# A transformer layer's expert part: the second pair's gate-up in four other PSUM banks, and one more 16 KB load place that is used once

**Profiler page.** The page is one execution under the profiler, slowest core; times in us unless marked ns, Lnnn a source line. Parts: engine busy times, 40 slices in busy tenths (PEclk is TensorE's granted clock), DMA queues, the critical chain, the costliest instruction groups (busy, mean ns, idle before and its releaser), DMA issues.

```text
span 1270.9 us, 14351 instructions
## 1 busy us (share of the span) xinstructions
PE 1186.6 (93%) x5911; PEld 647.5 (51%) x5911; DVE 305.4 (24%) x556; ACT 134.6 (11%) x269; POOL 0.5 (0%) x5
## 2 busy tenths in 40 slices
PE   9999999999999999989898989898998889898978
PEld 7877777888743434434342424343443424343433
DVE  2144221412302403213030303121121303030313
ACT  2233311101200000101010000000010101000000
POOL 0000000000000000000000000000000000000000
PEclk9999999999999899999999999999999999999999
DMA  9722322326699999999999999999999999999995
GB/s 380 321 95 87 118 100 100 133 85 267 244 389 392 431 407 428 428 426 427 428 429 429 429 429 428 429 429 428 429 429 427 428 428 429 429 429 428 429 427 223
DMA packets 36577, 446.36 MB, mean 351 GB/s; under 512 B 4000, under 2 KB 5152, under 8 KB 5568
## 3 DMA queue, kind: packets, MB, share of 16 engines
q1 hardware_dynamic: 35920, 443.63, 83.4%
q10 hardware_dynamic: 624, 2.25, 0.4%
HBM read 444.81 MB, written 1.05 MB: 351 GB/s over the span
## 4 chain that ended last, share of the span: by engine, by line
PE 66%; DMA 29%; issue 2%; DVE 2%; SPq 0%; ACT 0%; DVEq 0%; ACTq 0%
DMA ring<-in_w_down 29%; PE ps L475 20%; PE ps L747 18%; PE ps L769 11%; PE ps L713 5%; PE ps L790 3%; PE ps L736 3%; DVE arena L1319 1%; PE ps L551 1%; PE ps L756 1%; PE ps L549 0%; SPq L409 0%; PE ps L764 0%; PE ps L531 0%; PE ps L588 0%
## 5 line engine op out<-in xcount | busy, mean ns | idle before, releaser
L747 PE MATMUL ps<-ring,arena 128*64 128x512 f32 x1424 | 426.5, 614 | 34.2 <-DMA ring<-in_w_gate_up 34.2
L475 PE MATMUL ps<-arena,ring 128*128 128x256 f32 (+1 forms) x1184 | 268.4, 383 | 1.1 <-DVE arena L1203 1.1
L747 PEld LDWEIGHTS ps<-ring,arena 128*64 128x64 f32 x1424 | 138.0, 141 | 218.3 <-issue 218.3
L475 PEld LDWEIGHTS ps<-arena,ring 128*128 128x128 f32 x1184 | 221.0, 189 | 40.2 <-issue 7.9
L769 PE MATMUL ps<-ring,arena 128*64 128x512 f32 x768 | 230.6, 601 | 10.3 <-DMA ring<-in_w_down 10.3
L747 PE MATMUL ps<-arena 128*64 128x512 f32 x464 | 205.2, 594 | 5.8 <-DMA ring<-in_w_gate_up 5.7
L769 PE MATMUL ps<-arena 128*64 128x512 f32 x256 | 117.1, 611 | 19.5 <-DMA ring<-in_w_down 19.5
L1302 DVE COPY arena<-ps 128x1024 f32<-128x1024 f32 x16 | 19.6, 1224 | 416.2 <-PE ps L747 413.8
L769 PEld LDWEIGHTS ps<-ring,arena 128*64 128x64 f32 x768 | 75.4, 138 | 77.0 <-issue 77.0
L747 PEld LDWEIGHTS ps<-arena 128*64 128x64 f32 x464 | 61.2, 136 | 97.6 <-issue 89.5
L769 PEld LDWEIGHTS ps<-arena 128*64 128x64 f32 x256 | 34.7, 140 | 92.7 <-issue 75.1
(11 more groups left out here) (189 smaller groups left out, 532.0 us busy)
## 6 DMA issues: line engine op xcount, KB each, us to landing
ring<-in_w_gate_up SPq DMA_DIRECT2D x96, 2048.0 KB, 27.7
ring<-in_w_down SPq DMA_DIRECT2D x46, 2048.0 KB, 26.1
arena<-in_w_gate_up SPq DMA_DIRECT2D x32, 2048.0 KB, 26.9
ring<-in_mix_w SPq DMA_DIRECT2D x37, 1024.0 KB, 4.9
arena<-in_w_down SPq DMA_DIRECT2D x16, 2048.0 KB, 21.8
ring<-in_w_down SPq DMA_DIRECT2D x4, 1024.0 KB, 27.7
arena<-in_consts ACTq DMA_DIRECT2D x1, 1424.0 KB, 12.1
arena<-in_xT SPq DMA_DIRECT2D x2, 544.0 KB, 4.5
```

Source lines behind the costliest of these rows:

```text
L475: last = mm(ps[:, PROJ + half, 0:rhs.shape[-1]], w[:, k, half * P:(half + 1) * P], rhs, start=(k == 0), stop=(k == KC - 1))
L747: last = mm(ps[half, GATE + b], columns[:, j, half], w[x][:, at:at + 512], start=(j == 0), stop=(j == 7))
```

**Starting point.**

- time, median of 3 runs: 1272.59 us
- time of the profiled execution: 1272.79 us
- its span: 1270.9 us
- TensorE busy: 1186.6 us, 93% of the span
- VectorE busy: 305.4 us, 24%
- ScalarE busy: 134.6 us, 11%
- moved by DMA: 446.36 MB, 351 GB/s in the mean
- the chain that ended last: TensorE 66%, DMA 29%, issue 2%, VectorE 2%

**Reference program.**

```python
logits = (t @ w_router + b_router).astype(jnp.float32)
top_logit, top_idx = lax.top_k(logits, TOP_K)
top_w = jax.nn.softmax(top_logit, axis=-1)
...
gu = xb @ w_gate_up[e] + b_gate_up[e]          # (rows, 1024) @ (1024, 2048)
gate, up = jnp.split(gu, 2, axis=-1)
gate = jnp.minimum(gate, SWIGLU_LIMIT)
up = jnp.clip(up, -SWIGLU_LIMIT, SWIGLU_LIMIT)
act = (up + 1.0) * gate * jax.nn.sigmoid(SWIGLU_ALPHA * gate)
return act @ w_down[e] + b_down[e]             # (rows, 1024) @ (1024, 1024)
```

**Modification.**

- Unit 6 of the first pair gets a place of its own, used once. It is cut in three (8 KB, 4 KB and 4 KB a partition) and lies in `r_rv` (3072 columns) and `r_gate` (1024 columns). To free it, `hit` of the routing moves from `r_gate` to `root`. The loads after it each take the place one step earlier in the round (`+ 6` in place of `+ 7`), and the waits of the second set of loads are changed to suit.
- Gate-up of the second pair accumulates in banks 4 to 7. The first pair's transposes write to banks 0 to 3 and come after the second pair's first two gate-up units, not ahead of them.
- Down of the first pair writes banks 4 and 5, and so waits for both raw copies of the second pair.
- The product with `b_down` comes after down of the first pair, not ahead of it. VectorE and ScalarE have their first round written out in the new order: `add_up(0)`, which reads that product, stands after `hidden(1, ...)`.

```diff
-        hit = r_gate[:, 0:2 * TOPK * EXPERTS].rearrange("p (t r e) -> p t r e", t=2, r=TOPK)
+        hit = root[:, 0:2 * TOPK * EXPERTS].rearrange("p (t r e) -> p t r e", t=2, r=TOPK)
...
+        def split_place(x, lo, hi):
+            at = 2048 * x + lo
+            return r_rv[:, at:at + hi - lo] if at < 3072 else r_gate[:, at - 3072:at - 3072 + hi - lo]
...
             if j == 4:
                 return spare[1], spare_landed[1], 16
-            dst, arrived = homes[j if j < 4 else j - 1]
+            dst, arrived = homes[{0: 0, 1: 1, 2: 2, 3: 3, 5: 4, 7: 5}[j]]
...
-                turn_no = 12 * m + q + 7
+                turn_no = 12 * m + q + 6
...
             def first_units():
-                for j in range(8):
+                for j in (0, 1, 2, 3, 4, 5, 7):
...
-                        sp.wait_ge(proj_done, 2 * min(NU, 33 + 2 * (j - 5) + 1))
+                        sp.wait_ge(proj_done, 2 * (33 + (j - 5) + 1))
...
             def second_units():
                 for q in range(12):
                     if q == 0:
+                        sp.wait_ge(proj_done, 2 * NU)
+                    elif q == 1:
+                        sp.wait_ge(logit_folded, 1)
+                        src = both_experts_source(0, 6)
+                        for x, (lo, hi) in ((0, (0, 2048)), (1, (0, 1024)), (1, (1024, 2048))):
+                            sp.dma_start(split_place(x, lo, hi), src[:, x, lo:hi]).then_inc(split_landed, 16)
                         sp.wait_ge(u2_turned, 2)
-                    elif q < 5:
-                        sp.wait_ge(gu_used, q)
+                    elif q < 6:
+                        sp.wait_ge(gu_used, q - 1)
                     elif q < 8:
-                        sp.wait_ge(gu_used, q + 1)
+                        sp.wait_ge(gu_used, 2 * q - 6)
...
                 pe.wait_ge(xe_ready, 2)
-                turn_hidden(0, DOWN)
-
-            def second_gate_up():
                 for j in range(2):
-                    gate_up_both(j, place(0, j), xeT_1)
+                    gate_up_both(j, place(0, j), xeT_1, DOWN)
+                turn_hidden(0)
                 for i in range(1, 4):
-                    gate_up(i, lambda q: place(0, q), xeT_1)
-                pe.wait_ge(up_biased, 1)
-                pe.wait_ge(bdown_in, 16)
-                add_back(0, b_dn, wgtT)
+                    gate_up(i, lambda q: place(0, q), xeT_1, DOWN)
...
                 pe.wait_ge(act_ready, m + 1)
-                if not (isinstance(m, int) and m == 0):
+                if isinstance(m, int) and m == 0:
+                    pe.wait_ge(raw_copied, 4)
+                else:
                     pe.wait_ge(eout_ready, 2 * m)
                 down(0, [landed_unit(place(m, 8 + x, odd)) for x in range(2)])
-                turn_hidden(m + 1, GATE)
+                turn_hidden(m + 1)
                 down(1, [landed_unit(place(m, 10 + x, odd)) for x in range(2)])
+                if isinstance(m, int) and m == 0:
+                    pe.wait_ge(bdown_in, 16)
+                    add_back(0, b_dn, wgtT)
                 turn_weighted(m)
...
-            hidden(0, 0, DOWN)
+            hidden(0, 0)
+            weigh(0, 0, 0)
+            select(2, 0)
+            hidden(1, 1, DOWN)
             add_up(0)
-            with dve.Fori(0, last_m) as m:
+            columns_read(2, xeT, GATE)
+            add_up(4)
+            with dve.Fori(1, last_m) as m:
```

More of the change, by code:

```diff
@@ L268, in build @@
         landed = [sem(f"landed{i}") for i in range(SLOTS)]
+        split_landed = sem("split_landed")
         spare_landed = [sem(f"spare_landed{i}") for i in range(SPARES)]
@@ L328, in place @@
             if isinstance(m, int):
-                turn_no = 12 * m + q + 7
+                turn_no = 12 * m + q + 6
                 dst, arrived = homes[turn_no % 8]
                 return dst, arrived, 16 * (turn_no // 8 + 1)
-            turn_no = 12 * odd + q + 7
+            turn_no = 12 * odd + q + 6
             dst, arrived = homes[turn_no % 8]
@@ L728, in landed_unit, with gate_up_both @@
                 return dst
-            def gate_up_both(j, home, columns):
-                w = landed_unit(home)
+            def gate_up_both(j, home, columns, bank=GATE):
+                if home is None:
+                    pe.wait_ge(split_landed, 48)
+                else:
+                    w = landed_unit(home)
                 for b in range(4):
@@ L735, in gate_up_both, with gate_up @@
                         at = x * 2048 + b * 512
-                        last = mm(ps[half, GATE + b], columns[:, j, half], w[:, at:at + 512], start=(j == 0), stop=(j == 7))
+                        last = mm(ps[half, bank + b], columns[:, j, half], split_place(x, b * 512, b * 512 + 512) if home is None else w[:, at:at + 512], start=(j == 0), stop=(j == 7))
                 last.then_inc(gu_used, 1)
-            def gate_up(i, where, columns):
+            def gate_up(i, where, columns, bank=GATE):
                 w = [landed_unit(where(2 * i + x)) for x in range(2)]
@@ L746, in gate_up @@
                         for x, half in enumerate(halves):
-                            last = mm(ps[half, GATE + b], columns[:, j, half], w[x][:, at:at + 512],
+                            last = mm(ps[half, bank + b], columns[:, j, half], w[x][:, at:at + 512],
                                       start=(j == 0), stop=(j == 7))
@@ L750, in gate_up, with turn_hidden @@
                                 last.then_inc(gu_used, 1)
-            def turn_hidden(n, bank):
+            def turn_hidden(n):
                 pe.wait_ge(raw_copied, 2 * n + 2)
                 for c in range(16):
-                    last = turn(ps[:, bank + c // 4, (c % 4) * P:(c % 4 + 1) * P], gu_raw[:, c], ident)
+                    last = turn(ps[:, GATE + c // 4, (c % 4) * P:(c % 4 + 1) * P], gu_raw[:, c], ident)
                 last.then_inc(gu_turned, 1)
@@ L797, in first_pair @@
                         pe.wait_ge(xe_ready, 1)
-                    gate_up_both(j, first_place(j), xeT)
+                    gate_up_both(j, first_place(j) if j != 6 else None, xeT)
                 pe.wait_ge(sel_ready, 2)
@@ L802, in first_pair, with second_gate_up @@
                 gate_up_both(7, first_place(7), xeT)
+            def second_gate_up():
                 pe.wait_ge(xe_ready, 2)
-                turn_hidden(0, DOWN)
-            def second_gate_up():
                 for j in range(2):
-                    gate_up_both(j, place(0, j), xeT_1)
+                    gate_up_both(j, place(0, j), xeT_1, DOWN)
+                turn_hidden(0)
                 for i in range(1, 4):
-                    gate_up(i, lambda q: place(0, q), xeT_1)
-                pe.wait_ge(up_biased, 1)
-                pe.wait_ge(bdown_in, 16)
-                add_back(0, b_dn, wgtT)
+                    gate_up(i, lambda q: place(0, q), xeT_1, DOWN)
             def pair(m, odd=None, last_pair=False):
@@ L1034, in _, with raw_gate @@
             A(wgtT, ps[0:EXPERTS, WT, 0:TOK], ACT.Copy).then_inc(wgtT_ready, 1)
-            def raw_gate(n):
+            def raw_gate(n, bank=GATE):
                 act.wait_ge(gu_used, 8 * n + 8)
                 A(gu_raw[:, 0:8].rearrange("p (g j) f -> p g j f", g=2),
-                  ps[:, GATE:GATE + 2].rearrange("p g (f j) -> p g j f", j=4), ACT.Copy).then_inc(raw_copied, 1)
+                  ps[:, bank:bank + 2].rearrange("p g (f j) -> p g j f", j=4), ACT.Copy).then_inc(raw_copied, 1)
             def gate_sigmoid(n):
@@ L1060, in _ @@
             gate_sigmoid(0)
-            with act.Fori(0, last_m + 1) as m:
+            act.wait_ge(gu_turned, 1)
+            raw_gate(1, DOWN)
+            gate_sigmoid(1)
+            down_read(0)
+            weights_read(0)
+            with act.Fori(1, last_m + 1) as m:
                 raw_gate(m + 1)
@@ L1282, in columns_read, with hidden @@
                 V.tensor_copy(columns.rearrange("p (b c) s -> p b (c s)", b=2), ps[:, bank:bank + 2]).then_inc(xe_ready, 1)
-            def hidden(n, lap, turned=GATE):
+            def hidden(n, lap, raw=GATE):
                 def link(ins, k):
@@ L1302, in hidden @@
                 V.tensor_copy(gu_raw[:, 8:16].rearrange("p (g j) f -> p g j f", g=2),
-                              ps[:, UP:UP + 2].rearrange("p g (f j) -> p g j f", j=4)).then_inc(raw_copied, 1)
+                              ps[:, raw + 2:raw + 4].rearrange("p g (f j) -> p g j f", j=4)).then_inc(raw_copied, 1)
                 dve.wait_ge(gu_turned, n + 1)
-                biased(e_gate, turned, 0, gate_read, n + 1)
+                biased(e_gate, GATE, 0, gate_read, n + 1)
                 V.tensor_scalar(e_gate, e_gate, LIMIT, None, ALU.min).then_inc(gate_ready, 1)
-                biased(e_up, turned + 2, 1, up_biased, n + 1)
+                biased(e_up, UP, 1, up_biased, n + 1)
                 link(V.tensor_scalar(e_up, e_up, LIMIT, -LIMIT, ALU.min, ALU.max), 1)
```

**After the run.** New time over old: 0.9986, so close to no change.

The changed kernel takes 1269.9 us (median of 19 runs, 1269.14 to 1272.11), the kernel before in the same sessions 1272.3 us (19 runs, 1270.93 to 1274.82). The ratio is 0.9986, with a 95% interval of 0.9980 to 0.9992: some 1.8 us less (1.0 to 2.5).

The account below looks back on a forecast made before the run. DMA queues bound the kernel from 460 to 1250 us, so TensorE's gain before counts: waits of 1.4 us gone and new, 0.3 us for VectorE, about 0; the clock decides the rest. Forecast 1271.9 us, range 1268.8 to 1274.2.

Parts of the forecast that it names:

- The end moves by what TensorE gains before the queues last run dry, and by no more.: Queues last run dry just ahead of 448 us; bytes left are fixed, so only TensorE's sum between 379 and 441 us counts.
- The extra place gives nothing.: Loads before 350 us: 2 MB come sooner, but later loads wait for TensorE's uses as before; counted as nothing.
- TensorE's wait for a raw copy out of PSUM goes ahead of the transposes and comes again ahead of down, 1.4 us each.: Between 379 and 441 us: the first raw copy's wait, 1.4 us, goes; the same wait, 1.4 us, comes ahead of first down.
- The product, now behind down, waits for VectorE, 0.3 us.: The 4.5 us product with b_down moves behind down and waits for VectorE, late by the hidden part: estimated 0.3 us.
- The clock.: Around the product with b_down: half clock cost 3.3 us; its return leaves the time unchanged (slightly likelier), its absence gains 3 us.
- the case without a fall: At the product's new place, broken by waits and followed by other work, the clock stays up: 3 us gained, 1269.6 us.

**Why the prediction was right.**

Main cause: the kernel becomes 1.8 us faster (1.0 to 2.5) because TensorE's clock, which falls from 2.4 to 1.2 GHz in or just behind the product with b_down, stays down for 3.4 us in the changed kernel and not for 6.8 us. That brings the third pair's gate-up 1.43 us forward (92.11 us after the experts' first gate-up, before 93.54), and with it the transfers of the 800 us in which the queues set the time. With the new banks and order alone, without the extra place, the distance was 92.12 us and the time 2.0 us less; with the product's 32 rows replaced by 128 the fall was gone in both kernels, and the distance was 90.25 us in the kernel before and 90.48 us in the changed one. So the fall costs 3.29 us before (93.54 - 90.25) and 1.63 us after (92.11 - 90.48); apart from the clock the changed kernel is 0.2 us slower up to there.

- **The end moves by what TensorE gains before the queues last run dry, and by no more.** Right. The load that was issued at 447.99 us in the kernel before went out at 446.56, and 1.6 us of gain were still there 200 us later, at a down that waits for a transfer. The bound showed when the kernel before was run with 128 rows in the product: TensorE won 3.29 us, the queues no longer ran dry ahead of 448 us, and only 1.3 us were left at a down near 647 us; in the time no gain was shown (0.4 us less, -1.5 to +0.8).
- **The extra place gives nothing.** Right for this change, and too narrow as a rule. Alone it raised the rate between 340 and 360 us from 275 to 374 GB/s, the queues ran dry again ahead of the third pair (168 GB/s from 446 to 450 us, before 283), and the time moved by +0.6 us (-0.5 to +1.8). But the longer dry stretch leaves room for a larger gain of TensorE, and the forecast had no term for that. With 128 rows in the product, the changed kernel, which has the place, took 1269.07 us, and the kernel before, which hasn't, 1271.75 us, although TensorE reached the third pair no sooner in the first (90.48 against 90.25 us). Whether the place or the new order did that isn't told apart.
- **TensorE's wait for a raw copy out of PSUM goes ahead of the transposes and comes again ahead of down, 1.4 us each.** Right: 1.40 us ahead of down, none ahead of the transposes.
- **The product, now behind down, waits for VectorE, 0.3 us.** Right in kind, half the size: it took about 4.0 us, against 3.84 us in the kernel before with 128 rows and no fall.
- **The clock.** This is the mis-sized term. The prediction took the fall either to come back at the new place and cost about 3 us (time unchanged), or to stay away (3 us gained), and held the first slightly likelier. It came back, in the gather behind the product as forecast, but cost 1.6 us (5.16 us against 3.59): half of the 3.3 us that it had cost before. So the gain of 1.8 us lies between the two cases; the median is 2 us under the forecast 1271.9 us and inside its range. It is also within 0.3 us of the 1269.6 us that was forecast for the case without a fall, although the fall came back. No case had been made for a fall of another length, so that the time came out so well inside the range is in part luck.

The forecast tied the fall to the 32 rows, and the runs agree with it. TensorE had been busy without a gap when its clock fell in the kernel before, and a product of the same count and columns with 128 rows kept 1.00 in both kernels; its operands also held other numbers, so the rows alone weren't varied. The Trainium skill, in "TensorE: Matmul & The Clock Gate", section "What's actually happening", describes two states of the clock, 1.2 and 2.4 GHz, set by how busy the array has recently been. The two states agree with this case's windows (0.50 and 1.00); taken as the busy time that the profile prints, the rule disagrees with them, since the clock fell at 413.0 us with 2.00 of 2.00 us busy in the window before it, and the measurement decides.

Left open is why the half clock lasts 6.8 us in two kernels (before, and the extra place alone) and 3.4 us in three (the change, the new banks and order alone, and the change with the product put back ahead of down). So neither the extra place nor the new place of the product in the order is what halves it, nor what follows the product. Of the change there remain the second pair's gate-up in other banks and the transposes that come later and no longer wait; or the moment at which the product runs. Each length was read in one execution, so whether a kernel always has the same one isn't shown either.

**What to carry to other kernels.**

Find the last point where the transfer queues run dry, and for how long: what is won ahead of it is worth what it moves that point, and no more than the dry time. A buffer that is used once ahead of it gave nothing by itself here, as later loads waited for the compute as before; it lengthened the dry time. Look at the granted clock of each stretch before counting on an engine's durations; a run of matmuls with few rows was followed here by half clock in what stood behind it, so look at what such a run costs there. When a cost may come or stay away, ask also for the case in which it comes at half its size.

**What the runs showed of the hardware.**

- A product of 16 matmuls with 32 rows, 256 columns each, was followed by a fall of the granted clock from 1.00 to 0.50, 2.8 to 4.8 us after its start, in five kernels. TensorE was idle for 0.14 us at most within the product, and in the kernel before not at all in the 4 us ahead of the fall. With 128 rows, the same count and the same columns, the clock stayed at 1.00 in two kernels. The replaced operands also hold other numbers, so values and rows weren't varied apart.
- The time at half clock was 6.8 us or 3.4 us, nothing between, in five profiled executions with a fall there.
- The experts' first gate-up started between 346.7 and 348.4 us in seven profiled executions. In the one where it was latest (the new banks and order without the extra place), the granted clock had fallen in the gather ahead of it, to a mean of 0.91 over 340 to 360 us, and that gather took 5.44 us against 3.81 us. Up to there that kernel's TensorE program is the same as in the kernel before, where the first gate-up began at 347.41 us. So some 1 us of scatter comes from ahead of it, and differences of this size are read as distances in the trace.
